# Shrinking an unused pad tile from 232 to 8 floats: 896 bytes less ahead of the phase tiles in SBUF

**Profiler page.** How to read it: one execution, slowest core, us unless ns; L and a number is a source line. 1 busy time by engine, 2 the same in 40 slices (tenths; PEclk the granted TensorE clock), 3 DMA queues, 4 the chain that set the end, 5 groups by cost and what they waited for, 6 DMA issues and landing times. The chain is left out here.

```text
span 1470.4 us, 21371 instructions
## 1 busy us (share of the span) xinstructions
PE 1443.3 (98%) x8920; PEld 1269.0 (86%) x8920; DVE 966.4 (66%) x1163; ACT 736.2 (50%) x936; POOL 90.8 (6%) x106
## 2 busy tenths in 40 slices
PE   7999999999999999999999999999999999999998
PEld 7899999899998788888987888878888898788886
DVE  5867786687874666555886666556655578766644
ACT  5533853555543544445655444445444567544432
POOL 0000000000000000000540000000000036000000
PEclk9999999999999999999999999999999999999999
DMA  7735455676655477554524765556754473365542
GB/s 244 248 115 173 141 185 191 166 192 174 188 184 198 143 234 239 174 198 132 153 91 131 223 192 184 175 186 214 229 193 153 149 189 108 116 214 179 192 153 105
DMA packets 251412, 259.14 MB, mean 176 GB/s; under 512 B 26659, under 2 KB 213428, under 8 KB 251316
## 3 DMA queue, kind: packets, MB, share of 16 engines
q1 hardware_dynamic: 250432, 255.49, 55.1%
q10 hardware_dynamic: 884, 2.28, 0.4%
HBM read 256.69 MB, written 1.05 MB: 175 GB/s over the span
## 5 line engine op out<-in xcount | busy, mean ns | idle before, releaser
L1000 DVE TENSOR_TENSOR w_lo<-raw,w_hi 128x2048 fp32r<-128x2048 f32 x240 | 546.0, 2278 | 321.3 <-ACT w_hi L606 321.1
L606 ACT ACTIVATE w_hi<-raw 128x2048 fp32r<-128x2048 f32 x240 | 456.2, 1901 | 337.7 <-PE psm L1678 155.5
L1678 PE MATMUL stream<-a_hi,w_hi 128*128 128x256 f32 x1072 | 307.5, 287 | 2.7 <-DVE a_lo L1019 1.5
L1678 PE MATMUL stream<-a_hi,w_lo 128*128 128x256 f32 x1072 | 304.6, 284 | 0.0
L1678 PE MATMUL stream<-a_lo,w_hi 128*128 128x256 f32 x1072 | 304.5, 284 | 0.0
L1678 PE MATMUL stream<-w_hi,a_hi 128*128 128x512 f32 (+1 forms) x576 | 225.4, 391 | 8.2 <-DVE w_lo L1000 5.8
L1678 PE MATMUL stream<-w_hi,a_lo 128*128 128x512 f32 (+1 forms) x576 | 221.3, 384 | 0.0
L1678 PE MATMUL stream<-w_lo,a_hi 128*128 128x512 f32 (+1 forms) x576 | 221.0, 384 | 0.0
L1678 PEld LDWEIGHTS stream<-a_hi,w_hi 128*128 128x128 f32 x1072 | 206.9, 193 | 5.0 <-issue 2.9
L1678 PEld LDWEIGHTS stream<-a_lo,w_hi 128*128 128x128 f32 x1072 | 207.0, 193 | 0.1
L1678 PEld LDWEIGHTS stream<-a_hi,w_lo 128*128 128x128 f32 x1072 | 206.9, 193 | 0.0
(11 more groups left out here) (291 smaller groups left out, 1725.5 us busy)
## 6 DMA issues: line engine op xcount, KB each, us to landing
raw<-in_ffn_w_up SPq DMA_DIRECT2D x136, 512.0 KB, 5.0
raw<-in_ffn_w_down SPq DMA_DIRECT2D x104, 512.0 KB, 4.4
raw<-in_ffn_w_gate SPq DMA_DIRECT2D x88, 512.0 KB, 4.0
raw<-in_w_in SPq DMA_DIRECT2D x80, 512.0 KB, 4.7
raw<-in_w_out SPq DMA_DIRECT2D x24, 512.0 KB, 4.4
raw<-in_w_ret_o SPq DMA_DIRECT2D x8, 512.0 KB, 4.0
raw<-in_w_lru_o SPq DMA_DIRECT2D x8, 512.0 KB, 4.2
diag<-in_conv_diag SPq DMA_DIRECT2D x8, 512.0 KB, 5.7
```

Of the source, the lines that this page charges most:

```text
L606: nc.scalar.activation(w_hi[s][:, :, 0:n], raw[s][:, :, 0:n], ACT.Copy).then_inc(w_hi_ready, 1)
L1000: V.tensor_tensor(w_lo[s][:, :, 0:n], raw[s][:, :, 0:n], w_hi[s][:, :, 0:n].bitcast(F32), ALU.subtract).then_inc(w_split, 1)
L1678: return nc.tensor.matmul(dst, lhs, rhs, start=start, stop=stop, skip_group_check=True)
```

**Timings so far.**

- median of 3 runs: 1472.22 us (1470.33 to 1472.27)
- profiled execution: 1472.22 us, span 1470.4 us
- TensorE (matmul) busy: 1443.3 us, 98%
- TensorE (weight load) busy: 1269.0 us, 86%
- VectorE busy: 966.4 us, 66%
- ScalarE busy: 736.2 us, 50%
- GpSimd busy: 90.8 us, 6%
- mean granted TensorE clock: 0.997 of full
- DMA: 259.14 MB, 176 GB/s

**Reference program.**

```python
def first_block(x, ...):
    proj = rms_norm(x, norm1_w) @ w_in                 # 1024 -> 8192 columns
    q, k, v, g_ret, x_lru, y_lru, gate_ret, gate_lru = split(proj)
    y_a = (head_group_norm(chunkwise_retention(rotary(q), rotary(k), v)) * silu(g_ret)) @ w_ret_o
    y_b = (rg_lru(causal_depthwise_conv(x_lru)) * gelu(y_lru)) @ w_lru_o
    x = x + (sigmoid(gate_ret + b0) * y_a + sigmoid(gate_lru + b1) * y_b) @ w_out
    gate, val = split(rms_norm(x, norm2_w) @ ffn_w_up)  # 2 x 3072 columns
    x = x + (gelu(causal_depthwise_conv(gate)) * val) @ ffn_w_down
    return rms_norm(x, norm_f_w)

# second block, for each of 2 layers, with norms before and after each part:
#   swiglu_ffn (2 x 2816 hidden), hybrid_mixer, swiglu_ffn
def swiglu_ffn(h, w_gate, w_up, w_down):
    return (jax.nn.silu(h @ w_gate) * (h @ w_up)) @ w_down
```

**Patch.** The unused tile `pad` has 8 floats in each partition instead of 232. It takes 32 bytes instead of 928, and all tiles allocated behind it (the scopes `m1`, `ff` and `m2`) start 896 bytes lower. Nothing else differs.

```diff
@@ -242,7 +242,7 @@
         w2aug = sb("w2aug", [17, LAYERS, P])
 
 
-        pad = sb("pad", [P, 232])
+        pad = sb("pad", [P, 8])
         m1 = ExitStack()
         cos2, sin2 = sb("cos2", [P, T], scope=m1), sb("sin2", [P, T], scope=m1)
         e_xl = sb("e_xl", [P, KT, T + 4], scope=m1)
```

**Predicted.** The prediction took TensorE, busy 98% of the span, to bound the kernel. Its terms summed to 0 us on 1472.22 us; it forecast 1471.8 us, with a range of 1464 to 1478 us.

**Effect.** New time over old: 1.0058, so slower.

The changed kernel takes 1479.77 us (1478.87 to 1481.07, 4 runs) against 1471.28 us (1470.07 to 1472.27, 4 runs) for the kernel before: a ratio of 1.0058, with a 95% interval of 1.0045 to 1.0070. It is slower by 8.5 us.

The account below looks back on a forecast made before the run.

Parts of the forecast that it names:

- TensorE sets the end, and nothing but a rate can change: Whole kernel: TensorE is busy 98% of the span; no instruction, wait, transfer or traffic changes, so only instruction rates could matter.
- The first block's scratch and the mixer's tiles cost nothing from new addresses: VectorE operations at shifted or aligned starts take 476 to 483 ns; no start costs over 2%, engine busy 66%.
- The down projections run at the same rate from any address: 1344 matmuls with h_hi and h_lo take 389 to 391 ns, those with a_hi and a_lo 389 to 392: 0 us.
- The position within 128 bytes stays, so nothing changes: Tiles behind the pad: 896 bytes is a multiple of 128, so their position within 128 bytes stays; 0 us.
- h is streamed: Down projections: the 1344 matmuls on TensorE's path were said to stream h_hi and h_lo.
- The strongest way to the slower side: Matmuls reading hidden tiles: 5 ns on 1344 gives 6.7 us, so 1479 us; slower by over 0.2% had chance 0.20.

**Why the prediction was wrong.**

The kernel became 8.5 us slower (1471.28 to 1479.77 us) where 1471.8 us within 1464 to 1478 us was forecast. The main cause: the change puts the hidden tiles h_hi and h_lo, which TensorE loads as the stationary operand of the down projections, 128 bytes out of step, by a period of 256 bytes, with the weight tiles that it streams against them. Each of these 1344 matmuls then starts on average 233.1 ns after the one before it instead of 226.9 ns, 8.3 us in all. With the FFN's tiles alone put back, the kernel took 1471.3 us and the step was 226.9 ns.

- **TensorE sets the end, and nothing but a rate can change.** This held. Its busy time went from 1443.3 to 1452.4 us, with the same instructions and no wait that grew by as much as 1 us among its longest.
- **The first block's scratch and the mixer's tiles cost nothing from new addresses.** This held. With only these moved, the ratio to the kernel before was 1.0004 (0.9994 to 1.0014).
- **The down projections run at the same rate from any address, since the same form with a_hi and a_lo, which the pad does not move, takes the same 389 to 392 ns.** This is the step that failed. The two groups were no test of an address: a_hi started at 41088, h_hi at 161920 and w_hi0 at 98432 bytes, all 128 past a multiple of 1024. Their operands lay in the same relation. The trace of the kernel before held no 512-column pass of the weight tiles out of step, so it bore out the absence of a price only for the relation that it had. The term taken as 0 us was 8.3 us, from 6.2 ns on each of the 1344.
- **The position within 128 bytes stays, so nothing changes.** The arithmetic was right and the period wrong: a move of the region by 256 bytes left the step of the down projections at 226.9 ns (1470.07 us), one by 128 bytes made it 233.0 ns (1480.90 us), one by 64 bytes 228.9 ns (1473.17 us), each in one run.
- **h is streamed.** The prediction took the hidden tiles for the streamed operand. In the code they are the second argument of the matmul, the one that is loaded; w is streamed. This changed nothing in the sum, but it hid the question of which two reads run side by side. While w of one matmul is streamed, h of the next is loaded: in the trace of the kernel before a matmul starts at 620.04 us and the load for the next at 620.05 us.
- **The strongest way to the slower side: a few ns on each of the 1344 matmuls by meeting weight loads or other engines' accesses, 1479 us.** A loss of that kind is what happened, at 6.2 ns instead of 5. Of the two partners named, VectorE and ScalarE are ruled out by the trace: steps with both idle take 233.7 ns, with both busy 233.0 ns. The weight loads remain, and that they are the partner is an inference. The range ended at 1478 us, below the time of this very way; a mechanism that has a plain sum and can't be excluded belongs inside the range.

That the relation counts, and no address by itself, was shown by moving the weight tiles. With w 128 bytes higher, and a, b and h where they were, the 512-column passes with h and those with a and b (the other split activations, a_hi and a_lo, b_hi and b_lo) all went from 227 to 228 ns to 232 to 233 ns and the kernel took 1487.33 us. With w and h both 128 bytes higher, those with h were back at 227.0 ns, those with a and b stayed at 232 to 233 ns, and it took 1478.52 us. The same w is slow with one operand and fast with the other, and so is the same h, so neither address alone decides. That the cause is the two reads meeting, the load of one matmul and the stream of another, is an inference from this; what in the memory would make them meet, no run shows. The Trainium skill, "SBUF — State Buffer", section "Who interferes with whom", counts TensorE's two read ports, one for the moving operand and one for LDWEIGHTS, as independent, and says that "PE and ACT never wait on anyone". If the inference is right, these runs don't agree with that where the two reads of TensorE itself are concerned. What they show either way is that the step depends on how the two operands' addresses lie to each other, by 6.2 ns in 227, and here the measurement decides.

**What to carry to other kernels.**

In a kernel bound by back-to-back fp32r matmuls of 512 columns, let the loaded and the streamed operand start in step by 256 bytes; here 128 bytes out of step cost 2.7% of each such step, and the price shows in no wait, only in the distance between two starts. Weigh it against the 256-column passes, whose step fell by 1.2 ns when the weight tiles were moved by 128 bytes. A change in a tile's size by anything but a multiple of 256 bytes changes how everything behind it lies to what is ahead of it, so look at the addresses in the compiled program after any change of allocation, unused tiles included. And before two equal groups of rows are read as "the address doesn't matter", ask whether their addresses differ in the way that the change makes them differ.

**What the runs showed of the hardware.**

- The step of a 512-column fp32r matmul with a 128-column load beside it was 226.9 ns with starts in step by 256 bytes, 228.9 ns at 64 bytes and 233.0 to 233.1 ns at 128 bytes out of step, for the down projections; 233.1 and 233.2 ns with a and 232.3 and 232.4 ns with b.
- The 256-column passes, which load w and stream a or b, went the other way: in both kernels that had w 128 bytes higher their step was 118.8 ns, against 119.9 ns in the kernel before, the changed one and the four others that left w in place: 4.2 us over 3504 matmuls (steps under 150 ns). Whether this too is the relation or w's own address was not tried, nor was a layout that has the 256-column passes out of step and the 512-column passes in step.
- VectorE and ScalarE showed no price of the new addresses: the VectorE operation that reads e_xl, of the first block's scratch, takes 477 ns after the change, against 476 ns, and VectorE is busy 966.4 us in both, ScalarE 736.2 and 735.9 us.
